# RWKV scan: edge states summed on VectorE in a fused form with per-row scalars, in place of GpSimd

## The edit

GpSimd no longer sums the edge states. VectorE does, with scalar_tensor_tensor (out = in0 * scalar + in1, the scalar one value per partition), one instruction for each of the 4 pairs of 64 columns. It adds to the first direction's edge at slots 0 to 12 and to both at the last slot. The next state is made by the same form, four instructions in place of one product and one sum. The edge's start moves to VectorE as well, and the semaphore that held VectorE back until GpSimd had read t is gone.

```diff
             @block.gpsimd
...
-                link(TT(edge[:].rearrange("p (r j) c -> p r j c", r=2), init[:].rearrange("p (r j) c -> p r j c", r=2),
-                        none[:].unsqueeze(2).unsqueeze(3).broadcast_to([P, 2, PAIRS, HD]), ALU.mult))
                 join_blocks(0, range(NL))
                 for step in steps:
                     if step[0] == "invert" and step[1] + 1 < NG and step[3] == 1:
                         join_blocks(step[1] + 1, (step[2],))
-                    if step[0] == "carry" and step[2] == "S" and step[1] < SLOTS:
-                        s = step[1]
-                        pool.wait_ge(t_s, s + 1)
-                        for r in range(2):
-                            ins = TT(part[:, r], ts[s % 2][:], over(cg[:, r, :, s], shape), ALU.mult)
-                        ins.then_inc(held_s, 1)
-                        pool.wait_ge(held_s, s + 1)
-                        link(TT(edge[:], edge[:], fin[:], ALU.add))
-                        if s + 2 < SLOTS:
-                            pool.wait_ge(q_s, s + 1)
-                            beginning(s + 2)
-                        if s == SLOTS - 1:
-                            pool.sem_inc(edge_s, 1)
+                    if step[0] == "carry" and step[2] == "S" and step[1] + 2 < SLOTS:
+                        pool.wait_ge(q_s, step[1] + 1)
+                        beginning(step[1] + 2)

             @block.vector
...
+                link(TT(edge[:].rearrange("p (r j) c -> p r j c", r=2), init[:].rearrange("p (r j) c -> p r j c", r=2),
+                        none[:].unsqueeze(2).unsqueeze(3).broadcast_to([P, 2, PAIRS, HD]), ALU.mult))
...
                 def foreign_state(s):
                     dve.wait_ge(smm_s, s + 1)
-                    if s >= 2:
-                        dve.wait_ge(held_s, s - 1)
-                    TT(ts[s % 2][:], ps[:, 0:PAIRS], fq[s % 2][:], ALU.add).then_inc(t_s, 1)
+                    t = ts[s % 2]
+                    TT(t[:], ps[:, 0:PAIRS], fq[s % 2][:], ALU.add).then_inc(t_s, 1)
                     dve.wait_ge(t_s, s + 1)
                     if s + 1 < SLOTS:
-                        n = fq[(s + 1) % 2]
-                        link(TT(n[:], ts[s % 2][:], over(kg[:, :, s + 1], shape), ALU.mult))
                         dve.wait_ge(bg_s, s + 2)
-                        TT(n[:], n[:], bg[(s + 1) % 2][:], ALU.add).then_inc(q_s, 1)
+                        for p in range(PAIRS):
+                            ins = V.scalar_tensor_tensor(fq[(s + 1) % 2][:, p, :], t[:, p, :], kg[:, p, s + 1:s + 2],
+                                                         bg[(s + 1) % 2][:, p, :], ALU.mult, ALU.add)
+                        ins.then_inc(q_s, 1)
                         dve.wait_ge(q_s, s + 2)

+                    for r in range(1 if s + 1 < SLOTS else 2):
+                        for p in range(PAIRS):
+                            j = r * PAIRS + p
+                            ins = V.scalar_tensor_tensor(edge[:, j, :], t[:, p, :], cg[:, r, p, s:s + 1], edge[:, j, :],
+                                                         ALU.mult, ALU.add)
+                    ins.then_inc(edge_s, 1)
+                    dve.wait_ge(edge_s, s + 1)
+
                 def at_edges():
-                    dve.wait_ge(edge_s, 1)
+                    dve.wait_ge(edge_s, SLOTS)
```

More of the change, by code:

```diff
@@ L1290, in rwkv @@
         edge, fin = sb("rw_edge", [P, U, HD]), sb("rw_fin", [P, U, HD])
-        part, begin2 = fin[:].rearrange("p (r j) c -> p r j c", r=2), fin[:, 0:PAIRS, :]
+        begin2 = fin[:, 0:PAIRS, :]
         kg, cg, ig = sb("rw_kg", [P, PAIRS, SLOTS]), sb("rw_cg", [P, 2, PAIRS, SLOTS]), sb("rw_ig", [P, 2, PAIRS, SLOTS])
@@ L1298, in rwkv @@
         (prep_s, ct_s, u0_s, t0_s, y_s, ycp_s, um_s, tu_s, uu_s, uf_s, coef_s, bg_s, q_s, xmm_s, xcp_s, umm_s, ucp_s,
-         smm_s, t_s, held_s, edge_s, oq_s, fin_s, ymm_s, yread_s, compact_s, low_s, link_s, linkp_s) = (sem("rw_" + n) for n in (
+         smm_s, t_s, edge_s, oq_s, fin_s, ymm_s, yread_s, compact_s, low_s, link_s, linkp_s) = (sem("rw_" + n) for n in (
              "prep", "ct", "u0", "t0", "y", "ycp", "um", "tu", "uu", "uf", "coef", "bg", "q", "xmm", "xcp", "umm", "ucp",
-             "smm", "t", "held", "edge", "oq", "fin", "ymm", "yread", "compact", "low", "link", "linkp"))
+             "smm", "t", "edge", "oq", "fin", "ymm", "yread", "compact", "low", "link", "linkp"))
         read_s = [sem(f"rw_read{u}") for u in range(PREP)]
```

## What the kernel has to compute

```python
def rwkv7_scan(r, w, k, v, kk, a, s0):
    def step(S, xt):
        r_t, w_t, k_t, v_t, kk_t, a_t = xt
        sk = jnp.einsum('bhvk,bhk->bhv', S, kk_t)
        S = (S * w_t[:, :, None, :] - sk[..., None] * (kk_t * a_t)[:, :, None, :]
             + v_t[..., None] * k_t[:, :, None, :])
        y = jnp.einsum('bhvk,bhk->bhv', S, r_t)
        return S, y
    S, y = lax.scan(step, s0, xs)
...
# around it: projections, a retention scan, norms, merge, then
def peer_ffn(h, wq, sub_keys, u_tab, v_tab):   # top-k choice of experts, gathered rows of u_tab and v_tab
```

## Baseline

| | |
|---|---|
| time, median of 3 (lowest to highest) | 1529.55 us (1523.91 to 1535.9) |
| the profiled execution | 1541.17 us |
| its span, core 3, the slowest | 1539.4 us |
| spans of the 8 cores | 1496.0 to 1539.4 us |
| busy: PE, PEld, DVE, ACT, POOL | 1288.7, 891.6, 869.0, 286.2, 512.4 us |
| in the scan's stretch 675 to 710 us: PE, DVE, POOL busy | 31.23, 28.34, 28.33 us of 35 |
| in the stretch 710 to 745 us: PE, DVE, POOL busy | 29.12, 27.78, 19.92 us of 35 |

### One profiled run, no edit

One profiled execution on the slowest core, in us unless ns is written; L12 is line 12 of the kernel. 1 busy time (PEld: TensorE's weight loads), 2 busy tenths in 40 slices (PEclk: granted clock), 3 DMA queues, 4 the chain that ended last, 5 costly groups with the idle time before them and its releaser, 6 DMA issues. The chain is left out here.

```text
span 1539.4 us, 25868 instructions; the slowest of 8 cores (1496.0 to 1539.4 us)
## 1 busy us (share of the span) xinstructions
PE 1288.7 (84%) x10616; PEld 891.6 (58%) x10616; DVE 869.0 (56%) x1865; ACT 286.2 (19%) x548; POOL 512.4 (33%) x520
## 2 busy tenths in 40 slices
PE   6579999968887537888886787999898979898995
PEld 4579999967586526888775786333332323233331
DVE  2576611157389886777735156464656565656441
ACT  4200111123168431222221311010000010000000
POOL 1400000000000431777302023656565646556551
PEclk9599999988689658999998997999999999999998
DMA  9635311031053100000014468999998989999993
GB/s 293 211 121 200 117 56 56 28 112 49 20 207 120 58 1 3 4 4 3 3 60 139 140 182 294 307 295 321 306 306 295 318 288 294 306 322 303 327 318 96
DMA packets 74484, 264.82 MB, mean 172 GB/s; under 512 B 12212, under 2 KB 14836, under 8 KB 70400
## 3 DMA queue, kind: packets, MB, share of 16 engines
q0 software_dynamic: 52832, 200.83, 39.6%
q1 hardware_dynamic: 19840, 62.02, 12.1%
q10 hardware_dynamic: 1696, 0.33, 0.1%
HBM read 261.92 MB, written 1.23 MB: 171 GB/s over the span
## 5 line engine op out<-in xcount | busy, mean ns | idle before, releaser
L2295 DVE SCALAR_TENSOR_TENSOR pe_p<-pe_u,pe_xb 128x1024 f32<-128x1024 f32 (+1 forms) x176 | 214.9, 1221 | 250.9 <-issue 189.0
L2106 PE MATMUL pe_acc<-pe_v,pe_ws 128*32 128x512 f32 (+2 forms) x704 | 343.4, 617 | 2.6 <-DVE pe_summed L2314 2.6
L2009 POOL DMA_INDIRECT pe_u<-in_peer_u,pe_idxT x176 | 174.3, 991 | 232.3 <-DVE pe_p L2295 96.6
L2009 POOL DMA_INDIRECT pe_v<-in_peer_v,pe_idxT x176 | 164.7, 936 | 79.3 <-issue 37.5
L2106 PEld LDWEIGHTS pe_acc<-pe_v,pe_ws 128*32 128x32 f32 (+2 forms) x704 | 63.1, 108 | 188.2 <-issue 187.8
L2075 PE MATMUL pe_xb<-pe_x_hi,pe_one 86*128 86x512 f32 x352 | 161.8, 460 | 6.5 <-DVE pe_p L2295 4.4
L2075 PEld LDWEIGHTS pe_xb<-pe_x_hi,pe_one 86*128 86x128 f32 x352 | 68.6, 195 | 153.8 <-DVE pe_p L2295 77.8
L2076 PE MATMUL pe_xb<-pe_x_lo,pe_one 86*128 86x512 f32 x352 | 143.9, 409 | 0.0
L1051 POOL TENSOR_TENSOR oo_rc<-narrow,op_rw_cols 128x768 f32<-128x768 f32 x1 | 2.2, 2164 | 348.4 <-POOLq L96 348.4
L142 PE MATMUL wp_ps<-h_hi,wp_wh 128*128 128x372 f32 (+1 forms) x216 | 74.8, 346 | 12.4 <-DVE wp_wl L357 6.7
L2076 PEld LDWEIGHTS pe_xb<-pe_x_lo,pe_one 86*128 86x128 f32 x352 | 69.2, 197 | 8.7
(11 more groups left out here) (433 smaller groups left out, 2537.1 us busy)
## 6 DMA issues: line engine op xcount, KB each, us to landing
md_w<-in_ada_w POOLq DMA_DIRECT2D x17, 1024.0 KB, 7.9
nf_w<-in_w_narrow SPq DMA_DIRECT2D x17, 512.0 KB, 4.1
ps_w<-in_peer_wq SPq DMA_DIRECT2D x16, 512.0 KB, 6.8
raw<-in_w_qkv SPq DMA_DIRECT2D x6, 1024.0 KB, 4.8
wp_w<-in_w_wide SPq DMA_DIRECT2D x9, 512.0 KB
wide<-in_xT SPq DMA_DIRECT2D x8, 559.0 KB
md_lent<-in_ada_w SPq DMA_DIRECT2D x4, 1024.0 KB
np_w<-in_w_narrow SPq DMA_DIRECT2D x8, 512.0 KB, 4.9
```

The costliest lines, as they stand in the source:

```text
L2009: pool.indirect_dma_start(out=to[0:rows(n)], out_offset=None, in_=table, in_offset=bass.IndirectOffsetOnAxis(ap=idxT[0:rows(n), n:n + 1], ...
L2106: mm = MM(acc[b * BATCH:b * BATCH + size(b), at], wsel[group_of[m] % 2][0:rows(m), i, 0:size(b)], vb[m % NV][0:rows(m), at], start=(k % ST ...
L2295: V.scalar_tensor_tensor(prod[n % 2][0:r], ub[n % NU][0:r], 1.0, xb[n % 2][0:r], ALU.mult, ALU.mult, accum_out=dots[0:r, n:n + 1]).then_in ...
```

## On the chip

Run time went up by 0.96%.

The changed kernel takes 1541.22 us (median of 8 runs), the kernel before 1529.76 us beside it. The ratio is 1.0096 with a 95% interval of 1.0065 to 1.0127, which is 14.7 us more (9.9 to 19.4). The forecast was 1531 us in a range of 1522 to 1540.

The account below looks back on a forecast made before the run. The prediction took TensorE and VectorE handing work to each other to bound the scan. Plus 2 to 3.5 us for VectorE's work, minus 1 to 2 us, gave net about plus 1.5 us: 1531 us, range 1522 to 1540.

Parts of the forecast that it names:

- contention: In the RWKV scan: VectorE instructions beside GpSimd's may run shorter and rw_ct comes sooner, minus 1 to 2 us.
- The sum for VectorE's own work: VectorE per scan slot: a product and a sum out, eight 64-column instructions in; over seven groups plus 2 to 3.5 us.
- the hold: VectorE held some 0.5 us longer per slot, hidden by 1.33 us idle in a pair's first slot, slipping in the second.
- TensorE's one wait of 2.2 us for a mask: TensorE's single wait for GpSimd's rw_ct within 605 to 745 us; removing GpSimd work by itself buys at most those 2 us.
- The rival that the prediction named: Narrow instructions cost 0.28 us each without overlap, VectorE gains over 1.1 us per slot, near 1545 us; slower by over 1%: 0.07.

## Review

### Why the prediction was wrong: contention counted with the wrong sign

The measured time is 1541.2 us, 1.0096 times before, and lies 1.2 us outside the range of 1522 to 1540 us that was forecast around 1531 us. The kernel became slower by 14.7 us (9.9 to 19.4).

**Main cause.** VectorE and TensorE take turns in the scan, and a group of two slots grew by 1.33 us in the commonest case (19.30 to 20.63 us). Most of it, 0.94 us, is VectorE instructions that the change doesn't touch: they have both inputs in SBUF, the core's on-chip memory, and now wait longer until a GpSimd instruction has ended. The rest is VectorE's own new work, 0.39 us: the four edge sums of the second slot are 0.90 us, from which 0.31 us go off for a shorter next state and 0.20 us because the first slot's sums hide and VectorE's next step there (the update of rw_tt in the block inversion) comes earlier. Over the 14 slots the time from the first to the last state went from 128.9 to 137.0 us. With the edge sums left out it was 129.4 us. With GpSimd's beginnings left out, and all of VectorE's instructions kept, it was 130.4 us. Either cut takes back nearly all of that stretch, because the change also gains 0.51 us per group that stays. The whole kernel then took 5 us (3 less to 13 more) and 9 us (1 to 16) more than before, too wide to tell the two apart.

**The sum for VectorE's own work was right.** The prediction put the four new instructions at 0.8 to 0.9 us; they took 0.87 us. It put the hold at 0.5 us more per slot, hidden in the first slot of a pair and paid in the second; the update of rw_tt slipped 0.59 us there, and in the first slot 0.69 us of VectorE's idle time were left of 1.33. It forecast plus 2 to 3.5 us from this. By the trace it is 0.59 - 0.20 = 0.39 us per group, or 2.5 us over 6.5 groups.

**The step that failed is the contention.** The prediction said that VectorE instructions beside GpSimd's might run shorter and that GpSimd's masks (rw_ct) would come sooner, and took 1 to 2 us off. TensorE's one wait of 2.2 us for a mask is indeed gone after the change. But the VectorE instructions ran longer, by 0.94 us per group, some 6 us over 6.5 groups. The prediction had asked how much GpSimd works, not when. GpSimd lost its two products and its sum per slot, and its remaining work moved. Before the change one VectorE product of 64 columns (rw_small by own_row) ran for 0.22 us in a gap of GpSimd's, right behind a mask; after it, it started at 652.85 us into a mask that ran from 652.36 to 653.62 us, and ended at 653.70 us. That product stands in a chain at whose end TensorE waits, 8.2 us before and 12.6 us after in comparable stretches (605 to 745 and 605 to 752 us). With the beginnings left out the three VectorE instructions of this kind took 1.01 us less per group, and the group was 1.00 us shorter. The VectorE reduction just ahead of the product, with one input in SBUF, ran beside GpSimd at its usual 1.09 us.

On this the Trainium skill, SBUF — State Buffer, section "Who interferes with whom", says that a VectorE instruction with two SBUF inputs contends with a GpSimd instruction that reads SBUF, that the shared pair of ports is an exclusive lock and the order of issue decides which of the two blocks, and that on trn2 `tensor_reduce` does not contend. The trace agrees in all three: 0.22 us became 0.85 us, it ended 0.08 us behind GpSimd's instruction that had started first, and the reduction kept its 1.09 us.

**A duration was read as an instruction's own that held a wait.** The prediction took 0.73 us for the sum that made the next state, and expected the new form to bring the next state 0.3 us sooner. It came 0.31 us sooner, but not by the form. With that form alone, and the edge sums still on GpSimd, the kernel became 1.0% slower (0.4 to 1.6%): the four instructions took 2.72 us beside GpSimd's products and sum. With the old product and sum and the edge sums on VectorE, the old sum took 0.425 us, and the time from the first to the last state was that of the whole change, 137.0 us. So the 0.3 us were waiting for GpSimd's product, and the form gains nothing by itself.

**The rival that the prediction named** (narrow instructions of 0.28 us each that do not overlap, 1545 us) is nearer to the measured 1541.2 us than the forecast was, but by luck: one instruction does show 281 ns in the mean, but four in a row took 0.87 us, about 0.20 us from one start to the next.

**What stays open.** From the first mask to the last output the scan took 9.9 us more (225.3 to 235.2 us), and 11.2 us more in a second trace of the changed kernel; 8.1 us of it lie in the 14 slots. The rest lies ahead of them and behind, where cores of one trace already differ by over 2 us, and no cause is shown for it. From the last state to the last output it was 53.9 us before and 55.6 us after; eight edge sums stand there in a row (1.66 us), but with the same eight sums and the old product and sum for the next state it was 53.4 us. The scan alone reaches the lower edge of the interval of 9.9 to 19.4 us. In two other kernels its growth matched the whole: 16.4 us against 15 us with the new form for the next state alone, 39.8 against 37 us with GpSimd's old work put back. With the beginnings left out it was 3.2 against 9 us, inside a wide interval of 1 to 16 us. Whether the remaining 4 to 5 us of the change are more than the spread of the times was not settled.

### What to carry to other kernels

When work leaves GpSimd, ask where the rest of its work moves to and which VectorE instructions with two SBUF inputs stand at that moment; a lighter GpSimd can cost more than a busy one that keeps out of the way. Before pricing a saving from a row, look whether GpSimd ran beside it, and compare with the same shape beside an idle GpSimd (0.425 against 0.726 us here). Splitting one such instruction into four beside a busy GpSimd gives it more turns to lose: the four took 2.72 us instead of 0.87 us.

### What the runs showed of the hardware

- In these traces VectorE and GpSimd alternate by whole instructions when both read SBUF and VectorE has two inputs there. Four VectorE instructions of 64 columns took 0.87 us alone and 2.72 us beside three GpSimd instructions that took 1.20 us (two) and 1.32 us. GpSimd hardly lost beside the narrow four; its two products had taken 1.62 us beside the old wide pair.
- Eight narrow instructions per slot beside GpSimd's old work cost 28.7 us of carry over the same instructions in the changed kernel, where GpSimd was idle beside them (165.7 against 137.0 us).
- Instructions of this form with 64 columns show 280 ns each but start some 0.20 us apart, so four of them take 0.87 us and not 1.12 us.
